# Filter spectrum moved beside the projection and kept for a layer, attention by pairs of heads woven with the convolution, second modulation beside the recurrence

**Profile.** One profiled execution on the slowest core, in us unless ns is written; L12 is line 12 of the kernel. 1 busy time (PEld: TensorE's weight loads), 2 busy tenths in 40 slices (PEclk: granted clock), 3 DMA queues, 4 the chain that ended last, 5 costly groups with the idle time before them and its releaser, 6 DMA issues. The chain is left out here.

```text
span 3356.0 us, 36201 instructions
## 1 busy us (share of the span) xinstructions
PE 2439.6 (73%) x12687; PEld 1359.9 (41%) x12687; DVE 2074.1 (62%) x4615; ACT 610.6 (18%) x1453; POOL 1735.7 (52%) x1559
## 2 busy tenths in 40 slices
PE   6868766678777978866577696687787676666666
PEld 3637442245344635422134353174574422222222
DVE  1245399856788865887466775424353998565554
ACT  1142111121142211111011221021321111000011
POOL 0000047876665753787677677400000478777775
PEclk9878888899788988989788897897588889888888
DMA  5250379999787987999999899940003799999998
GB/s 214 89 208 3 113 266 343 349 380 400 279 289 265 346 326 264 358 336 348 406 392 383 315 363 377 402 162 6 1 3 113 267 342 345 395 407 361 405 409 340
DMA packets 296905, 953.72 MB, mean 284 GB/s; under 512 B 28621, under 2 KB 87252, under 8 KB 290199
## 3 DMA queue, kind: packets, MB, share of 16 engines
q0 software_dynamic: 221184, 805.40, 63.9%
q1 hardware_dynamic: 73846, 143.35, 11.8%
q10 hardware_dynamic: 1696, 2.67, 0.2%
HBM read 950.26 MB, written 1.05 MB: 283 GB/s over the span
## 5 line engine op out<-in xcount | busy, mean ns | idle before, releaser
L1750 PE MATMUL expert_sum<-expert_rows,diag 128*128 128x512 f32 x2204 | 1242.8, 704 | 550.9 <-DMA expert_rows<-in_peer_v,experts 491.2
L1724 POOL DMA_INDIRECT expert_rows<-in_peer_u,experts x768 | 872.1, 1136 | 788.1 <-DVE experts L1606 402.0
L1724 POOL DMA_INDIRECT expert_rows<-in_peer_v,experts x768 | 857.2, 1116 | 315.3 <-issue 209.8
L1750 PEld LDWEIGHTS expert_sum<-expert_rows,diag 128*128 128x128 f32 x2204 | 448.1, 219 | 1228.7 <-DMA expert_rows<-in_peer_v,experts 771.2
L1795 DVE CUSTOM_DVE_ANT_0 expert_rows<-expert_rows,H 128x1024 f32<-128x1024 f32 x512 | 617.9, 1223 | 236.4 <-DMA expert_rows<-in_peer_u,experts 224.5
L1795 DVE CUSTOM_DVE_ANT_0 expert_rows<-expert_rows,mix 128x1024 f32<-128x1024 f32 x256 | 308.8, 1224 | 143.9 <-DMA expert_rows<-in_peer_u,experts 121.7
L1815 DVE SCALAR_TENSOR_TENSOR side_sum<-expert_rows,weight,side_sum 128x1024 f32<-128x1024 f32 x211 | 270.9, 1284 | 66.7 <-DMA expert_rows<-in_peer_v,experts 63.8
L1769 ACT ACTIVATE diag<-ident,weight 128x128 f32<-128x128 f32 x551 | 190.5, 391 | 460.9 <-DVE weight L1801 229.2
L564 PE MATMUL z_ps<-HT,w_in_ring 128*128 128x256 f32 x1184 | 266.2, 385 | 6.8 <-PEq L209 3.8
L564 PEld LDWEIGHTS z_ps<-HT,w_in_ring 128*128 128x128 f32 x1184 | 228.8, 194 | 55.9 <-issue 20.7
L1523 PE MATMUL query_ps<-HT,S 128*128 128x256 f32 x768 | 183.7, 397 | 26.5 <-DMA S<-in_peer_wq 23.1
(11 more groups left out here) (333 smaller groups left out, 2801.6 us busy)
## 6 DMA issues: line engine op xcount, KB each, us to landing
mod_w<-in_mod_w SPq DMA_DIRECT2D x48, 1024.0 KB, 9.4
w_in_ring<-in_w_in SPq DMA_DIRECT2D x25, 1536.0 KB, 10.5
S<-in_peer_wq SPq DMA_DIRECT2D x24, 1024.0 KB, 5.6
w_out<-in_w_out SPq DMA_DIRECT2D x12, 1024.0 KB, 9.1
expert_rows<-in_peer_u,experts POOLq DMA_INDIRECT x768, 6.5
expert_rows<-in_peer_v,experts POOLq DMA_INDIRECT x768, 6.6
dft<-in_k_dft SPq DMA_DIRECT2D x3, 1024.0 KB
cand<-in_peer_k SPq DMA_DIRECT2D x6, 512.0 KB, 9.3
```

What stands on the lines that cost most here:

```text
L1724: po.indirect_dma_start(out=self.ring[:, r.n % RING, :], out_offset=None, in_=g.tables[r.table], in_offset=bass.IndirectOffsetOnAxis(ap=se ...
L1750: mm = pe.matmul(self.acc[:, j, :], self.diag[:, v.rank % DIAGS, :], self.ring[:, v.n % RING, j * BANK:(j + 1) * BANK], start=first, stop= ...
```

**Timings so far.**

| | us |
|---|---|
| median of 3 runs | 3365.32 (3345.60 to 3369.92) |
| the profiled execution | 3357.82, its span 3356.0 |
| TensorE busy | 2439.6 (73% of the span) |
| VectorE busy | 2074.1 (62%) |
| mean granted TensorE clock | 0.856 of full |
| first layer, latent pass, with rows: Hyena's first product u | at 828.5 |
| same pass: Hyena's last reciprocal | at 891.0 |
| same pass: attention's last scaling | at 989.7 |
| same pass: its output projection's first matmul | at 1187.4 |
| bytes of the gathered rows | 805.40 MB in 1,536 gathers, 0.524 MB each |

**Computes.**

```python
def hyena_filter(L, w1, b1, w2, b2, w3, b3, freq):   # depends on the layer only; L = 256 for both kinds
    ...
    h = jnp.sin(freq[0] * (z @ w1 + b1))
    h = jnp.sin(freq[1] * (h @ w2 + b2))
    h = (h @ w3 + b3).astype(f32).reshape(L, 2, HY_CH)
    ...
    h = h * window[:, None, :]
    k = jnp.concatenate([h[:, 0], jnp.zeros((1, HY_CH), f32), h[:0:-1, 1]], axis=0)
    return k * lax.rsqrt(jnp.sum(k * k, axis=0, keepdims=True) + 1e-6)

def hyena_mix(z, filt, d_bias):
    ...
    u = x1 * v
    y = jnp.fft.irfft(jnp.fft.rfft(u, n=n, axis=1) * jnp.fft.rfft(filt, n=n, axis=0)[None], n=n, axis=1)[:, :L]
    return (x0 * (y + u * d_bias)).astype(z.dtype)

def context_attention(qc, kc, vc, sink):
    s = jnp.einsum('bqgjd,bkgd->bgjqk', qc, kc).astype(jnp.float32) * scale
    p = jax.nn.softmax(jnp.concatenate([s, sink_b], axis=-1), axis=-1)[..., :Lc].astype(vc.dtype)
    return jnp.einsum('bgjqk,bkgd->bqgjd', p, vc).reshape(B, Lc, AT_W)
# windowed_gqa: the same for the latent tokens, over 256 latent keys in a band and 256 context keys
# per layer: rmsnorm of the convolution's and of the attention's output, then [hyena | rwkv | attention] @ w_out
```

**Modification.** The filter's spectrum is computed once per layer, in steps of a stage of its own (FilterSpectrum) that is interleaved with the context pass's projection, and kept in on-chip memory for the latent pass. So it is computed in the second layer's context pass too, where Hyena isn't run, and no longer in either latent pass. The tables of the transform are loaded apart from those of the filter; in the context passes both are asked for during the norm ahead of the projection.

Attention works on the two heads that share a tile (partitions 0 to 63 and 64 to 127) as one of 8 units. The product with the values is made once for two units (four head rows), transposed: the values are the weights, the probabilities are the moving operand (256 columns), the two heads write the two halves of the output's partitions. The reciprocals of the sums are spread to columns by 128-column matmuls against the identity. The result lies in columns, so the transposes at the end go, and the mean of squares is a matmul with ones.

In the two passes without rows, Hyena and attention share a phase, with scratch memory taken from idle tensors. In the latent pass with rows they stay two phases, and the rows are dealt anew (projection 36 to 38, Hyena 18 to 14, attention 26 to 28 slots; the share of second-table rows summed by TensorE in the attention goes from 2 to 5 eighths). The second modulation of the first layer moves from the attention to the recurrence's chunks.

```diff
 class Phase:
...
+    def __init__(self, nc, g, st, idle=()):
         self.nc, self.g, self.st, self.sem = nc, g, st, g.sems.begin(st)
+        self.rooms = [tensor[:].rearrange(f"p {' '.join('abc'[:n])} -> p ({' '.join('abc'[:n])})") for tensor, n in idle]
     def sb(self, name, shape, dt=F32):
+        count = math.prod(shape[1:])
+        for n, room in enumerate(self.rooms):
+            if dt == F32 and count <= room.shape[1]:
+                self.rooms[n] = room[:, count:]
+                dims = dict(zip("abcdefg", shape[1:]))
+                return room[0:shape[0], 0:count].rearrange(f"p ({' '.join(dims)}) -> p {' '.join(dims)}", **dims)
         return self.st.enter_context(self.nc.sbuf_tensor(self.g.name(name), shape, dt))
...
+class Bases:
+    def __init__(self, g, keep, inverse):
+        self.g, self.count = g, 4 if inverse else 2
+        self.dft = keep("dft", [P, self.count, 2, SEQ])
...
+    def begin(self, dma):
+        self.g.bases_in.load(dma, self.dft[:], self.g.dram["k_dft"][:, 0:self.count])
...
+class FilterSpectrum(Stage):
...
+    steps = 8
...
+        self.even, self.odd = tables.window[:, :, 0:HY_CH], tables.window[:, :, HY_CH:512]
+        self.small, self.wide = (ph.psum(n, [P, BANK])[:, :] for n in ("filter_small_ps", "filter_ps"))
...
+    def tensor(self, pe):
+        g, T = self.g, self.tables
+        g.filter_in.wait(pe)
+        g.bases_in.wait(pe)
+        pe.matmul(self.layer(0), T.w1[:], T.emb[:], start=True, stop=True).then_inc(self.layer_in, 1)
+        yield
+        pe.wait_ge(self.sin_done, 1)
+        pe.matmul(self.layer(1), T.w2[:], self.hid[:, 0, :], start=True, stop=True).then_inc(self.layer_in, 1)
+        yield
+        pe.wait_ge(self.sin_done, 2)
+        for t in range(2):
+            if t:
+                pe.wait_ge(self.F_done, 1)
+            pe.matmul(self.wide, self.hid[:, 1, t * P:(t + 1) * P], T.w3[:], start=True, stop=False)
+            pe.matmul(self.wide, g.ones[0:1, :], T.b3[:], start=False, stop=True).then_inc(self.filt_in, 1)
+            yield
+        pe.wait_ge(self.sq_done, 1)
+        for n in range(4):
+            mm = pe.matmul(self.small[:, 0:HY_CH], g.ones[:], self.sq[:, n // 2, (n % 2) * HY_CH:(n % 2 + 1) * HY_CH], start=n == 0, stop=n == 3)
+        mm.then_inc(self.norm_sum, 1)
+        yield
+        pe.wait_ge(self.sides_done, 1)
+        for f in range(2):
+            if f:
+                pe.wait_ge(self.K_done, 1)
+            for q, (basis, side) in enumerate(((self.bases.cos, self.even), (self.bases.sin, self.odd))):
+                for t in range(2):
+                    mm = pe.matmul(self.wide[:, q * HY_CH:(q + 1) * HY_CH], basis(t, f), side[:, t, :], start=t == 0, stop=t == 1)
+            mm.then_inc(self.K_in, 1)
+            yield
+        yield
...
+    def vector(self, ve):
...
+        for k in range(2):
+            ve.wait_ge(self.layer_in, k + 1)
+            a, n = self.arg[:], self.turns[:]
+            step(ve.tensor_scalar(a, self.layer(k), par(f"hy_b{k + 1}", 0), par("hy_freq", k), ALU.add, ALU.mult))
...
+            ve.tensor_scalar(a, a, PI_BELOW, -PI_BELOW, ALU.min, ALU.max).then_inc(self.arg_ready, 1)
+            yield
+        g.filter_in.wait(ve)
+        for t in range(2):
+            ve.wait_ge(self.filt_in, t + 1)
+            ve.tensor_tensor(self.F[:, t, :], self.wide, self.tables.window[:, t, :], ALU.mult).then_inc(self.F_done, 1)
+            if t == 0:
+                yield
+        ve.wait_ge(self.F_done, 2)
+        ve.tensor_tensor(self.sq[:], self.F[:], self.F[:], ALU.mult).then_inc(self.sq_done, 1)
+        yield
+        ve.tensor_tensor(self.even, self.F[:, :, 0:HY_CH], self.F[:, :, HY_CH:512], ALU.add)
+        ve.tensor_tensor(self.odd, self.F[:, :, HY_CH:512], self.F[:, :, 0:HY_CH], ALU.subtract).then_inc(self.sides_done, 1)
+        ve.wait_ge(self.norm_sum, 1)
+        ve.tensor_scalar(self.rk[:], self.small[:, 0:HY_CH], 1e-6, None, ALU.add).then_inc(self.eps_done, 1)
+        ve.wait_ge(self.root_done, 1)
+        step(ve.reciprocal(self.rk[:], self.rk[:]))
+        yield
+        for f in range(2):
+            ve.wait_ge(self.K_in, f + 1)
+            ve.tensor_tensor(g.spectrum[:, f, :, :], self.wide.rearrange("p (q c) -> p q c", q=2), self.rk[:].unsqueeze(1).to_broadcast([P, 2, HY_CH]),
+                             ALU.mult).then_inc(self.K_done, 1)
+            yield
...
 class Hyena(Stage):
...
-    steps = 9
-
-    def __init__(self, ph, l, tables):
+    steps = 5
...
+    def __init__(self, ph, l, bases, banks=None):
...
-        self.K = sb("filter_spectrum", [P, 2, 2, HY_CH])
...
-        pe.wait_ge(self.sin_done, 1)
-        pe.matmul(ps[0:HY_HID, 1, 0:SEQ], self.w2[:], self.hid[:, 0, :], start=True, stop=True).then_inc(self.layer_in, 1)
-        yield
-        pe.wait_ge(self.sin_done, 2)
-        for t in range(2):
-            pe.matmul(ps[:, 2 + t, :], self.hid[:, 1, t * P:(t + 1) * P], self.w3[:], start=True, stop=False)
-            mm = pe.matmul(ps[:, 2 + t, :], g.ones[0:1, :], self.b3[:], start=False, stop=True)
-        mm.then_inc(self.filt_in, 1)
-        yield
+        g.bases_in.wait(pe)
...
-        yield
-        pe.wait_ge(self.F_done, 1)
-        for n in range(4):
-            mm = pe.matmul(ps[:, 0, 0:HY_CH], g.ones[:], self.sq[:, n // 2, (n % 2) * HY_CH:(n % 2 + 1) * HY_CH], start=n == 0, stop=n == 3)
-        mm.then_inc(self.norm_sum, 1)
-        yield
-        pe.wait_ge(self.F_done, 2)
-        for f in range(2):
-            for q, (basis, side) in enumerate(((C, self.even), (Sn, self.odd))):
-                for t in range(2):
-                    mm = pe.matmul(ps[:, 2 + f, q * HY_CH:(q + 1) * HY_CH], basis(t, f), side[:, t, :], start=t == 0, stop=t == 1)
-        mm.then_inc(self.K_in, 1)
...
+    def group_at(self, n, first):
+        k = (n - first) // 2
+        return k if n >= first and (n - first) % 2 == 0 and k < 4 else None
     def tensor(self, pe):
         g, w, K = self.g, self.w, self.keys
...
-        for n in range(self.U + 2):
+        for n in range(self.U + 4):
             if n < self.U:
-                t, head = self.units[n]
-                j, h = head // 2, head % 2
+                t, j = self.units[n]
                 if n == 0:
                     pe.wait_ge(self.kv_done, 2)
                     if w:
                         pe.wait_ge(self.rope_done, 2)
-                if n >= 2:
-                    pe.wait_ge(self.max_done, n - 1)
-                k = g.KV[64 * h:64 * h + 64, 0, 0:K] if j // 2 == h else self.KS[64 * h:64 * h + 64, 0:K]
-                pe.matmul(self.sps[:, n % 2, 0:K], g.S[64 * h:64 * h + 64, Q0 + j, t * P:(t + 1) * P], k, start=True, stop=True).then_inc(self.s_in, 1)
-            if 0 <= n - 1 < self.U:
-                m = n - 1
-                pe.wait_ge(self.exp_done, m + 1)
-                if m >= 2:
-                    pe.wait_ge(self.pt_out, m - 1)
+                for h in range(2):
+                    if n:
+                        pe.wait_ge(self.max_done, 2 * n - 1 + h)
+                    half = slice(64 * h, 64 * h + 64)
+                    k = g.KV[half, 0, 0:K] if j // 2 == h else self.KS[half, 0:K]
+                    pe.matmul(self.sps[:, h, 0:K], g.S[half, Q0 + j, t * P:(t + 1) * P], k, start=True, stop=True).then_inc(self.s_in, 1)
+            m = n - 1
+            if 0 <= m < self.U:
+                for h in range(2):
+                    pe.wait_ge(self.exp_done, 2 * m + h + 1)
+                    if m:
+                        pe.wait_ge(self.pt_out, 2 * m - 1 + h)
+                    for i in range(K // P):
+                        mm = pe.transpose(self.tps[:, h, i * P:(i + 1) * P], self.E[:, m % 2, h, i * P:(i + 1) * P], g.ident[:])
+                    mm.then_inc(self.pt_in, 1)
+            c = self.group_at(n, 3)
+            if c is not None:
+                kv = c % 2
+                pe.wait_ge(self.pt_out, 4 * c + 4)
+                pe.wait_ge(self.den_done, 2 * c + 2)
+                if c >= 2:
+                    pe.wait_ge(self.o_done, c - 1)
                 for i in range(K // P):
-                    mm = pe.transpose(self.tps[:, m % 2, i * P:(i + 1) * P], self.E[:, m % 2, i * P:(i + 1) * P], g.ident[:])
-                mm.then_inc(self.pt_in, 1)
-            if n >= 2:
-                m = n - 2
-                kv = self.units[m][1] // 4
-                pe.wait_ge(self.pt_out, m + 1)
-                if m >= 2:
-                    pe.wait_ge(self.o_done, m - 1)
-                for i in range(K // P):
-                    mm = pe.matmul(self.out_ps[:, m % 2, 0:64], self.PT[:, m % 2, i * P:(i + 1) * P],
-                                   self.VT[:, i, 64 * kv:64 * kv + 64], start=i == 0, stop=i == K // P - 1)
+                    for h in range(2):
+                        pe.matmul(self.out_ps[64 * h:64 * h + 64, c % 2, 0:SEQ], self.VT[:, i, 64 * kv:64 * kv + 64],
```

(206 more changed lines are left out.)

147 lines of the change are left out of this document (67 added, 80 removed).

**Forecast.** Phases without rows follow one another, so every microsecond counts; second-layer latent attention is bound by TensorE at the low clock. Terms -23 - 60 - 30 + 5 + 5 = -103 take 3365 to about 3262 us, range 3205 to 3315.

**Effect.** Faster: a run takes 3.9% less time than it did.

The changed kernel takes 3230.53 us (median of 4 runs, 3228.53 to 3234.56) against 3363.88 us of the kernel before in the same runs: a ratio of 0.961 (95% interval 0.958 to 0.964), some 133 us less.

A forecast was written before the change was run, and what follows sets the result against it.

The forecast's parts named there:

- the three pieces that I had priced as gains: First context pass net -23 us, second layer's latent pass -60, Hyena and attention of the latent pass with rows -30.
- the small terms: Latent pass with rows: the projection's two further slots give back 5 us.
- Attention bound by TensorE at the low clock, and shortened by pairs: Second layer's latent pass: overlapping heads bring Hyena and attention to 78 us against 137.5, so -60.
- My 6 us for a pair: Second layer's latent attention: a pair of heads needs about 6 us of TensorE instead of 9.3.
- Halves of the array at work together: Second layer's latent attention: two heads on separate halves of the array should overlap, about 6 us instead of 9.3.
- First context pass: Shared phase about 60 us, 42 less; about 9 given back in the projection, 10 beside the chunks; net -23.
- Hyena's wait on VectorE's chain: First context pass: TensorE busy 28.8 of Hyena's 46.5 us; without the spectrum, Hyena's remainder hides in attention's gaps.
- Latent pass with rows: Hyena and attention 30 us shorter without the filter chain and with shorter attention; 5 given back in the projection.
- Second layer's context projection: The filter and 2 MB more of tables among its rows cost 5 us.
- The strongest way that I had named to the other side: Halves don't overlap, clock stays low; wider value products and the filter's steps stall rows: 3410 us; slower by over 1% 0.02.

The follow-up runs named there:

- the kernel with two phases: Changed kernel with Hyena and attention again run as two phases in the two passes without rows, each with the new code: 3268.45 us, ratio 0.975.

**Why the prediction was right, and which of its terms were off.**

The change made the kernel 133 us faster (3363.88 to 3230.53 us); I had forecast 103 us, to 3262 us, with a range of 3205 to 3315 that holds the measured time. The main cause of the outcome is the shared phase of Hyena and attention in the two passes where no rows are gathered beside them: 138.5 to 67.2 us in the second layer's latent pass and 103.9 to 46.8 us in the first context pass, 128.4 us together, while 49.6 us are paid back in other phases and the rest gains another 50.6. In the larger of the two, 20 of the 71 us come from computing the filter elsewhere; the remaining 51 come from working on two heads at once, much of it because TensorE's clock rose (a mean of 0.54 in the attention before, 0.81 in the shared phase after), and from filling gaps with the convolution.

The sum was off by 26 us, and that it was not off by more is partly luck: the three pieces that I had priced as gains came out 21.7 us better, phases that I had not priced at all 16.0 us better, and the cost in the second layer's context projection 12.8 us worse; the small terms make up the last 1.4.

- **Attention bound by TensorE at the low clock, and shortened by pairs: right in direction, wrong in the split.** I expected two heads on separate halves of the array to overlap and a pair to need 6 us of TensorE instead of 9.3, so -60 us for the phase; it was -71. The runs divide it. With the spectrum alone moved out, Hyena fell from 47.3 to 27.1 us (-20). With attention by pairs but no weaving, attention fell from 91.1 to 54.0 us (-37). Weaving the two took another 14 (81.0 to 67.2). In the other order the split is another: weaving alone, with one head at a time, took 22 us off (118.2 to 95.9), and the pairs then 29. The overlap was real, but it was the smaller part of the pairs' gain: with the same matmuls ordered so that the halves seldom followed one another, the woven phase took 79.4 us instead of 67.2, while one head at a time took 95.9. My 6 us for a pair took the clock to stay at 1.2 GHz, so the -60 rested on a wrong premise and came near the -71 in part by luck.
- **The step that I had left out is the clock.** Before, in the second layer's latent pass, TensorE issued attention's matmuls almost without a gap and yet was granted 0.50:

```profile
2332.70:2405.00 72.30, 70.33 (x220) 47.23 (x220) 22.43 (x96) 23.78 (x64) 0.00 (x0) 0.50 0.00 1
```

The same loop by pairs, in the kernel with two phases, ran at 1.00:

```profile
2292.10:2324.00 31.90, 27.43 (x184) 16.02 (x180) 13.84 (x55) 22.36 (x61) 0.00 (x0) 1.00 0.00 1
```

One head's unit took 4.65 us at 1.2 GHz and 2.48 at 2.4 GHz; by pairs, at 2.4 GHz, four head rows took 8.01 us (2297.30 to 2305.31 in that kernel's timeline), 2.00 each. Over 16 units that is 74.4, 39.7 and 32.0 us: an estimate from these loops gives 35 of 42 us to the clock and 8 to the shorter loop, when the clock is counted first. The woven runs say the same: busy time times clock is 76.25 x 0.66 = 50 us for one head at a time and 62.82 x 0.82 = 52 with the halves kept apart, nearly the same work, and yet 16.5 us lie between the two phases (95.9 and 79.4).

Which property of the new matmuls lifts the clock is not shown. No single part is needed in every kernel: the mean is 0.88 with attention by pairs and no woven convolution, and 0.82 woven with little overlap of the halves. But the traces show what ran when the clock rose. In the kernel with two phases it rose among score matmuls on both halves, 5 us before the first product with the values, so that product was not what lifted it there. With the halves apart it rose first while the convolution's matmuls ran, and later among products with the values. With one head at a time it rose twice, both times while the convolution's matmuls ran, and after the first of them the very loop that had run at 1.2 GHz ran five units at 2.4. Among one head's own matmuls it never rose, in 72 us of the kernel before or in two stretches of about 17 us woven. So the clock rose both among the matmuls of the pairs and among those of the convolution, and how much of the gain in the woven phases belongs to which is open. Nor was the clock low everywhere before: the first context pass's attention, one head at a time, had a mean of 0.87, and it rose there between two groups of the modulation's matmuls. The Trainium skill, "TensorE: Matmul & The Clock Gate", Part 1, says that a gate sets the clock by how busy the engine has lately been. By that rule this loop, busy 97% of the time, should have run at 2.4 GHz and taken some 40 us for its 16 units; the trace shows 1.2 GHz and 74, so busy time as the records count it doesn't tell the clock.
- **Halves of the array at work together: right, for part of the matmuls.** I had expected the matmuls of two heads, one on each half, to overlap. In five of the eight units of the second layer's latent pass the score matmuls of the two heads start 0.01 us apart and take one head's time (1.1 us at 2.4 GHz); in three the second starts some 0.85 us later, once VectorE has read the scores before it, and both take 2.0 us (at 2.4 GHz). With the halves put apart, all attention phases together lose 29 us (7.2, 9.9, 12.2) and the kernel 22 us. The Trainium skill, "TensorEngine Tiling (Array Packing)", Key Properties, says that different tiles can run matmuls in parallel; the trace agrees.
- **First context pass: the phase was over-sized, the paybacks under-sized.** I forecast 60 us for the shared phase and it takes 46.8 (-57 instead of -42). I forecast 9 and 10 us given back in the projection and the chunks, and it was 13.6 and 14.6. Net -28.8 instead of -23. Unwoven, Hyena and attention took 28.7 + 37.0 = 65.7 us, so weaving hid 19 us there, more than in the other pass. That Hyena's wait on VectorE's chain would be filled was right: VectorE's share of the phase rose from 43% (43.8 of 102.5) to 62%.
- **The moved modulation is what lets that phase be short.** With it put back beside the attention, the attention phase took 54.0 us instead of 37.0, at 321 GB/s, and the chunks 85.7 instead of 98.6. The move alone is worth 4 us by the phases, too little for the total to show. I had priced only its matmuls, and missed that its 16 MB had set the length of the attention phase before (56 us at 312 GB/s; by pairs, with the same loads beside it, it is still 54.0).
- **Latent pass with rows: -33 instead of -25, right in kind.** Hyena fell from 68.5 to 38.3 us and now moves 406 GB/s, the pace of the queues; attention gave only 4.4 with 28 slots instead of 26. I had taken the two together at -30; it was -34.6. The projection's two further slots cost 1.5 us, not 5. The spectrum alone shortened Hyena by 18.9 us with its 18 slots still in it, so the filter's chain, not the gathers, had set that phase; 4.4 us of it came back in the attention behind.
- **Second layer's context projection: the worst-sized term.** I forecast 5 us for the filter among the rows and it was 17.8 (132.9 to 150.7). TensorE stood 13.9 us before the filter's first matmul, for tables that came late, and every later sum of gathered rows stood behind it in order. Taking away the wait on the transform's tables left one of 10.1 us on the filter's own and gave nothing in the total; the phase took 146.2 us, and kernels that kept the wait took 144.7 to 150.7 us in it. So how much of the 17.8 is this wait stays open.
- **What I had not forecast:** the choice of experts after the latent pass got 7.9 us shorter and the rest 8.1 (6.3 in the last choice of experts with the rows behind it and 4.7 in the norm ahead of the second layer's context projection, against 2.9 lost elsewhere). All kernels with the new deal of the rows show 315 to 322 us from first to last instruction of the choice after the latent pass, both kernels with the old deal 326 and 328. That the deal is the cause was not tested. The 6.3 us mean little: that last stretch is the same code in all eight kernels and takes 755 to 774 us.

The strongest way that I had named to the other side, 3410 us if halves don't overlap and the clock stays low, asked for two things that both came out the other way. Even with the halves apart the clock rose and the kernel stood some 22 us above the changed one.

**What to carry to other kernels.**

When TensorE is the bound of a loop, read the granted clock of that very stretch before counting columns: here a loop busy 97% of the time ran at 1.2 GHz for 72 us, and attention by pairs ran at 2.4 GHz, which by the estimate above was worth four times what the shorter loop was. Look also at what ran when the clock rose: the old loop ran at 2.4 GHz too once the convolution's matmuls had stood in it. The scores of two heads of 64 rows cost one when both matmuls can start together, and full price when something stands between or the second has to wait for another engine. Before a stage is moved beside another, ask what each needs of the queues: 16 MB of loads set the length of any phase they stand in, and look at when the tables of a small stage land, since what follows it in order on the engine stands behind it.

**What the runs showed of the hardware.**

- The granted clock did not follow TensorE's busy share: 0.50 at 70.33 of 72.30 us busy with one head at a time (64-row scores of 512 columns, 128 x 128 transposes, 64-column products), 1.00 at 27.43 of 31.90 us busy by pairs. In the second layer's latent attention the clock rose, in four kernels, among score matmuls and transposes of two heads on both halves, among products of 64-column weights with 256 moving columns, and among the convolution's matmuls of 128 x 128 weights with 256 moving columns. Through 72 us of one head at a time by itself it did not rise.
- Matmuls of 64 rows on the two halves of the array, issued one after the other, took 1.12 us for both when they started together and 1.12 us each when a transpose stood between them (2.4 GHz, 512 columns, fp32).
- The product with the values of four head rows and the spread of the reciprocals took 2.3 us with the two halves of the output's partitions in turn, and 3.2 us with one half after the other (2.4 GHz, 2249.19 to 2251.50 in the changed kernel, 2265.01 to 2268.24 with the halves apart).
